# A hybrid linear-attention and mixture-of-experts decoder step: the samples' old and new states regrouped for fewer TensorE instructions

**Trace summary.** How to read it: one execution, slowest core, us unless ns; L and a number is a source line. 1 busy time by engine, 2 the same in 40 slices (tenths; PEclk the granted TensorE clock), 3 DMA queues, 4 the chain that set the end, 5 groups by cost and what they waited for, 6 DMA issues and landing times.

```text
span 1240.8 us, 15101 instructions
## 1 busy us (share of the span) xinstructions
PE 1163.3 (94%) x6229; PEld 641.3 (52%) x6229; DVE 468.7 (38%) x811; ACT 253.4 (20%) x420; POOL 29.9 (2%) x48
## 2 busy tenths in 40 slices
PE   8999999999999997998898979989988998999995
PEld 7999999988444432443353324333433443343333
DVE  4676565665723231313132323222231322332226
ACT  4643434411201111111111111011101110110113
POOL 0000110200000000000000000000000000000001
PEclk9999999999999998999898989999998998999998
DMA  9735544691799999999999999999999999999995
GB/s 371 261 102 213 179 149 153 254 364 69 280 427 410 412 426 432 431 428 434 429 435 428 435 428 434 430 433 431 431 434 428 435 428 435 429 434 424 428 427 206
DMA packets 27242, 453.50 MB, mean 365 GB/s; under 512 B 3341, under 2 KB 3469, under 8 KB 8248
## 3 DMA queue, kind: packets, MB, share of 16 engines
q1 hardware_dynamic: 17424, 271.75, 53.0%
q10 hardware_dynamic: 5840, 167.91, 31.5%
q0 software_dynamic: 3936, 13.25, 3.2%
HBM read 446.70 MB, written 6.31 MB: 365 GB/s over the span
## 4 chain that ended last, share of the span: by engine, by line
PE 62%; DMA 30%; DVE 4%; ACT 1%; issue 1%; SPq 0%; DVEq 0%; ACTq 0%
PE bank L1161 24%; DMA ring<-in_w_gu 22%; PE bank L788 12%; PE bank L1187 11%; DMA arena<-in_w_gu 3%; PE bank L1211 3%; PE bank L1134 3%; DMA ring<-in_w_last 3%; DMA ring<-in_w_down 2%; PE bank L845 2%; PE bank L878 1%; DMA arena<-in_w_gk 1%; PE bank L937 1%; PE bank L924 1%; PE bank L857 1%
## 5 line engine op out<-in xcount | busy, mean ns | idle before, releaser
L1161 PE MATMUL bank<-ring,arena 128*64 128x512 f32 x1504 | 343.5, 611 | 40.2 <-DMA ring<-in_w_gu 40.0
L1161 PEld LDWEIGHTS bank<-ring,arena 128*64 128x64 f32 x1504 | 110.8, 141 | 250.2 <-issue 218.4
L788 PE MATMUL bank<-arena_r,ring_r 128*128 128x320 f32 x832 | 179.2, 316 | 1.4 <-DVE ring_r L1749 1.4
L1187 PE MATMUL bank<-ring,arena 128*64 128x512 f32 x752 | 171.1, 597 | 0.1
L2161 DVE SCALAR_TENSOR_TENSOR arena_r<-bank,arena,arena_r 64x512 fp32r<-64x512 f32 x62 | 46.5, 749 | 273.2 <-ACT arena_r L1619 272.8
L1161 PE MATMUL bank<-arena 128*64 128x512 f32 x544 | 127.0, 620 | 15.6 <-DMA arena<-in_w_gu 15.6
L788 PEld LDWEIGHTS bank<-arena_r,ring_r 128*128 128x128 f32 x832 | 136.2, 188 | 2.7 <-DVE ring_r L1749 1.7
L2126 DVE COPY arena<-bank 128x512 f32<-128x512 f32 x32 | 22.1, 691 | 275.7 <-PE bank L1161 275.7
L1607 ACT ACTIVATE arena<-bank 128x512 f32<-128x512 f32 x32 | 19.1, 598 | 420.2 <-PE bank L1161 420.2
L1187 PEld LDWEIGHTS bank<-ring,arena 128*64 128x64 f32 x752 | 50.5, 136 | 92.9 <-issue 89.9
L1161 PEld LDWEIGHTS bank<-arena 128*64 128x64 f32 x544 | 38.8, 143 | 92.9 <-issue 75.7
(11 more groups left out here) (309 smaller groups left out, 964.9 us busy)
## 6 DMA issues: line engine op xcount, KB each, us to landing
ring<-in_w_gu SPq DMA_DIRECT2D x24, 4096.0 KB, 23.4
ring<-in_w_down ACTq DMA_DIRECT2D x15, 4096.0 KB, 24.3
ring<-in_w_gu ACTq DMA_DIRECT2D x15, 4096.0 KB, 32.6
ring<-in_w_gu SPq DMA_DIRECT2D x16, 2048.0 KB, 13.5
ring<-in_w_mix SPq DMA_DIRECT2D x31, 1024.0 KB, 5.2
arena<-in_w_gu SPq DMA_DIRECT2D x7, 4096.0 KB, 23.3
ring<-in_w_down SPq DMA_DIRECT2D x11, 2048.0 KB, 28.8
arena<-in_w_gu SPq DMA_DIRECT2D x10, 2048.0 KB, 13.2
```

Of the source, the lines that this page charges most:

```text
L788: last = mm(o[:, 0:NT], w[a][:, c, f0:f0 + 128], rhs[b][:, c, :], start=c == 0 and a + b == 0, stop=c == chunks - 1 and a == 1)
L1161: last = mm(ex[i][side * CAP:(side + 1) * CAP, :], xgt[:, 2 * j + c, block * CAP:(block + 1) * CAP], w[:, c, i * D + side * 512:i * D + (s ...
L1187: last = mm(ex[4][side * CAP:(side + 1) * CAP, :], actt[:, 4 * j + c, :], w[:, c, side * 512:(side + 1) * 512], start=j == 0 and c == 0, s ...
```

**Timings so far.**

| what | value |
|---|---|
| time, median of 3 runs | 1243.48 us (1242.36 to 1243.64) |
| profiled execution, own time | 1242.72 us |
| its span in the profile | 1240.8 us |
| busy: TensorE, VectorE, ScalarE | 1163.3, 468.7, 253.4 us |
| chain that ended last | PE 62%, DMA 30%, DVE 4%, ACT 1%, issue 1% |
| mean DMA rate over the span | 365 GB/s |

**Task.**

```python
def step(s, inp):
    qc, kc, vc, gc = inp
    b = jnp.cumsum(gc, axis=1)
    b_ref = b[:, C // 2:C // 2 + 1]
    a = jnp.einsum('bihd,bjhd->bhij', qc * jnp.exp(b - b_ref), kc * jnp.exp(b_ref - b))
    a = jnp.where(mask, a, 0.0)
    o = (jnp.einsum('bhij,bjhv->bihv', a, vc)
         + jnp.einsum('bihd,bhdv->bihv', qc * jnp.exp(b), s))
    b_last = b[:, -1]
    s = (jnp.exp(b_last)[..., None] * s
         + jnp.einsum('bjhd,bjhv->bhdv', kc * jnp.exp(b_last[:, None] - b), vc))
    return s, o
```

**Change tried.** For each head:

- Old states times q: 16 float32 matmuls of 128 x 128 weights (the state) and 8 columns become 8 matmuls (os) whose weights are q of 32 tokens (four samples) and whose 256 columns are a state; each writes 32 partitions of one bank, so every sample's state meets the tokens of its whole group of four. ScalarE copies that bank to SBUF (old_out), and 4 matmuls of 32 columns turn it and pick each token's own sample, with a strided view of the identity as the selector (own_rows). They stand between the passes of g(2h+1), which wait for the copy (old_ready).
- Samples' new states: keys and values are packed for each group of four samples in 96 rows (keys high, high, low against values high, low, high, the first two swapped in the second group), so that one pass per sample stands where two passes of 128 rows stood; the product low times low is no longer taken. The masked keys are built in two operations instead of one.
- Chunk states times q: the 6 matmuls stand one by one between the passes of the samples' new states instead of after a times v.
- kv: the two row halves alternate.

Once, before the heads: the products a are taken in their 64 x 64 diagonal blocks, with 5 masked copies instead of 12; ScalarE copies the samples' turned keys in four pieces and VectorE takes their low part in two.

```diff
             + [x for h in range(HEADS) for x in
-               [("o", h, 0), ("o", h, 1), ("g", 2 * h), ("kv", h, 0), ("kv", h, 1), ("g", 2 * h + 1)]
+               [("os", h), ("g", 2 * h), ("kv", h, 0), ("kv", h, 1), ("o", h, 0), ("o", h, 1), ("g", 2 * h + 1)]
                + [("kvs", h, i) for i in range(4)] + [("ga", 2 * h), ("ga", 2 * h + 1), ("rms", h)]]
...
 for _name, _n in (("ident", 128), ("ones", 128), ("pmask", 128), ("smask", 64), ("upto", 128),
-                  ("iota64", 64), ("iota32", 32), ("bmask", B), ("rcnt", 64)):
+                  ("iota64", 64), ("iota32", 32), ("bmask", 4), ("rcnt", 64)):
     CST[_name] = (NCST, _n)
...
     put("iota32", np.arange(32))
-    put("bmask", p[:, None] % NS // L == np.arange(B))
+    put("bmask", p[:, None] % 32 // L == np.arange(4))
     t = np.arange(16)
...
         o_parts = (reg_r(VR, 8 * NT, 8), reg_r(OT, 8 * NT, 8))
+        group_mask = ar_r[0:96, CONST + CST["bmask"][0]:CONST + CST["bmask"][0] + 4]
         pg = (reg_r(QR, 4 * NT, 4), reg_r(KLT, 4 * NT, 4))
...
         sq = reg(QE, 2 * NT, 2)
+        old_out = sq[:, :, 0:2 * 128].rearrange("p v (g n) -> p v g n", g=2)
+        own_rows = ar[:, CONST:CONST + 160].rearrange("p (j k) -> p j k", k=40)[:, :, 0:8]
         rms = reg(RMS, NT)
...
         klm = reg_r(KR, B * DK, B)
-        klt_s = ar_r[:, KLT + 1024:KLT + 1536]
+        klt_s = (ar_r[:, KLT + 1024:KLT + 1536],
+                 ring_r[:, XLOW:XLOW + 2, :].rearrange("p s n -> p (s n)")[:, KC * NT + 1024:KC * NT + 1536])
         v_s = [ring_r[:, XLOW:XLOW + 2, :].rearrange("p s n -> p (s n)")[:, KC * NT + 512 * i:KC * NT + 512 * (i + 1)]
...
         sq_ready = sem("sq_ready")
+        old_ready = sem("old_ready")
         ot_ready = sem("ot_ready")
...
                 for c in range(chunks):
-                    if between is not None:
-                        between(c)
+                    if between is not None and c % 2:
+                        between(c // 2)
                     for a, b in THREE:
...
                 for h in range(HEADS):
-                    last = mm(o[0:n, h * n:(h + 1) * n], ke[:, h, t0:t0 + n], qe[:, h, t0:t0 + n], start=True, stop=True)
+                    for p0 in range(0, n, C):
+                        at = h * n + p0
+                        last = mm(o[p0:p0 + C, at:at + C], ke[:, h, t0 + p0:t0 + p0 + C], qe[:, h, t0 + p0:t0 + p0 + C],
+                                  start=True, stop=True)
                 last.then_inc(full(("a", t))[0], 1)
...
             for h in range(HEADS):
-                outs = [claim(("o", h, vc)) for vc in range(2)]
                 pe.wait_ge(ss_in[h], 16)
-
-                def old_states(vc):
-                    def one(b):
-
-                        s0 = NP + b * L
-                        mm(outs[vc][:, s0:s0 + L], ss_st[h % 2][:, b, vc * 128:(vc + 1) * 128],
-                           q[:, h, s0:s0 + L], start=b == 0, stop=False, skip_group_check=True)
-                    return one
-                weights_times("g", 2 * h, xt, between=old_states(0))
+                o = claim(("os", h))
+                for g in range(2):
+                    for j in range(4):
+                        last = mm(o[32 * j:32 * j + 32, g * DV:(g + 1) * DV], q[:, h, NP + 32 * g:NP + 32 * g + 32],
+                                  ss_st[h % 2][:, 4 * g + j, :], start=True, stop=True)
+                last.then_inc(full(("os", h))[0], 1)
+                weights_times("g", 2 * h, xt)
                 if h == 0:
                     pe.wait_ge(klt_ready, 3)
                     pe.wait_ge(v_ready, 1)
-                for half in range(2):
-                    o = claim(("kv", h, half))
-                    for c2 in range(2):
+                pair = [claim(("kv", h, half)) for half in range(2)]
+                for c2 in range(2):
+                    for half in range(2):
                         p0 = half * C
-                        last = mm(o[:, c2 * DV:(c2 + 1) * DV], klt[p0:p0 + C, c2, h * 128:(h + 1) * 128],
+                        last = mm(pair[half][:, c2 * DV:(c2 + 1) * DV], klt[p0:p0 + C, c2, h * 128:(h + 1) * 128],
                                   v[p0:p0 + C, c2, h * DV:(h + 1) * DV], start=True, stop=True)
-                    last.then_inc(full(("kv", h, half))[0], 1)
-                weights_times("g", 2 * h + 1, xt, between=old_states(1))
+                        if c2 == 1:
+                            last.then_inc(full(("kv", h, half))[0], 1)
+                outs = [claim(("o", h, vc)) for vc in range(2)]
+                pe.wait_ge(old_ready, h + 1)
+
+                def old_states(i):
+
+                    vc, g = divmod(i, 2)
+                    s0 = NP + 32 * g
+                    mm(outs[vc][:, s0:s0 + 32], old_out[:, vc, g, :], own_rows, start=g == 0, stop=False,
+                       skip_group_check=True)
+                weights_times("g", 2 * h + 1, xt, between=old_states)
                 if h == 0:
...
                            start=False, stop=False, skip_group_check=True)
-                    for c in range(1, NP // C):
-                        last = mm(o[:, c * C:(c + 1) * C], sp_st[:, h % 2, c - 1, vc * 128:(vc + 1) * 128],
-                                  q[:, h, c * C:(c + 1) * C], start=False, stop=c == NP // C - 1,
-                                  skip_group_check=True)
-                    last.then_inc(full(("o", h, vc))[0], 1)
+                def chunk_state(vc, c):
+
+                    done = mm(outs[vc][:, (c + 1) * C:(c + 2) * C], sp_st[:, h % 2, c, vc * 128:(vc + 1) * 128],
+                              q[:, h, (c + 1) * C:(c + 2) * C], start=False, stop=c == 2, skip_group_check=True)
+                    if c == 2:
+                        done.then_inc(full(("o", h, vc))[0], 1)
                 pe.wait_ge(klm_ready, h + 1)
                 pe.wait_ge(vs_ready, h + 1)
                 for i in range(4):
                     o = claim(("kvs", h, i))
                     for half in range(2):
-                        for a in range(2):
-                            last = mm(o[:, half * DV:(half + 1) * DV], klm[:, 2 * i + half, :], v_s[h % 2][:, a, :],
-                                      start=a == 0, stop=a == 1)
+                        last = mm(o[:, half * DV:(half + 1) * DV], klm[0:96, 2 * i + half, :], v_s[h % 2][0:96, i // 2, :],
+                                  start=True, stop=True)
+                        if i < 3:
+                            chunk_state(*divmod(2 * i + half, 3))
                     last.then_inc(full(("kvs", h, i))[0], 1)
...
                 act.wait_ge(*full(("kt", t)))
-                A(klt[:, t, :] if t < 2 else klt_s[0:NS, :], bank(("kt", t))[0:n, :], ACT.Copy).then_inc(klt_ready, 1)
+                if t < 2:
+                    A(klt[:, t, :], bank(("kt", t))[0:n, :], ACT.Copy).then_inc(klt_ready, 1)
+                    continue
+                for g in range(2):
+                    for p0 in (0, 32):
+                        last = A(klt_s[g][p0:p0 + 32, :], bank(("kt", t))[32 * g:32 * g + 32, :], ACT.Copy)
+                last.then_inc(klt_ready, 1)
             act.wait_ge(klt_ready, 3)
...
                     act.wait_ge(*full(("kvs", h - 2, 3)))
-                for p0 in (0, NS):
-                    last = A(v_s[h % 2][p0:p0 + NS, 0, :], v[0:NS, 2, h * DV:(h + 1) * DV], ACT.Copy)
+                own = v[0:NS, 2, h * DV:(h + 1) * DV]
+                A(v_s[h % 2][0:NS, :, :], own.unsqueeze(1).broadcast_to([NS, 2, DV]), ACT.Copy)
+                for g in range(2):
+                    last = A(v_s[h % 2][NS:NS + 32, g, :], own[32 * g:32 * g + 32, :], ACT.Copy)
                 last.then_inc(vs_high, 1)
+                act.wait_ge(*full(("os", h)))
+                if h:
+                    act.wait_ge(*full(("rms", h - 1)))
+                A(old_out, bank(("os", h))[:, :].rearrange("p (g v n) -> p v g n", g=2, v=2), ACT.Copy).then_inc(old_ready, 1)
+                act.wait_ge(old_ready, h + 1)
+                act.sem_inc(freed(("os", h)), 1)
                 for i in (2 * h, 2 * h + 1):
...
                 m = cst("pmask" if t < 2 else "smask", p=n).bitcast(i32)
-                for h in range(HEADS):
-                    last = V.copy_predicated(at_[0:n, t, h * n:(h + 1) * n], m, bank(("a", t))[0:n, h * n:(h + 1) * n])
+                for p0 in range(0, n, C):
+                    rows = slice(p0, p0 + C)
+                    dst, src = [x.rearrange("p (h i) -> p h i", h=HEADS)[:, :, p0:p0 + C]
+                                for x in (at_[rows, t, 0:HEADS * n], bank(("a", t))[rows, 0:HEADS * n])]
+                    last = V.copy_predicated(dst, m[rows, p0:p0 + C].unsqueeze(1).broadcast_to([C, HEADS, C]), src)
                 last.then_inc(at_ready, 1)
             dve.wait_ge(at_ready, 3)
             for t in range(3):
                 dve.sem_inc(freed(("a", t)), 1)
             dve.wait_ge(klt_ready, 3)
             dve.wait_ge(*full(("kt", 2)))
```

(20 more changed lines are left out.)

**Effect.** Run time went up by 0.86%.

| | before | changed |
|---|---|---|
| time, median of 4 runs | 1243.56 us (1242.36 to 1244.29) | 1253.11 us (1252.33 to 1256.26) |
| profiled execution, own time | 1242.72 us | 1256.26 us |
| its span | 1240.8 us | 1254.3 us |

The ratio is 1.0086, 95% interval 1.0074 to 1.0098: slower by about 10 us, where 3.9 us faster was forecast.

The account below looks back on a forecast made before the run. The four heads bind on TensorE, with an equally long second path to VectorE's prompt states. 4 x (1.0 - 0.1) = 3.6, with 0.3 for kv and a products 3.9: 1243.5 - 3.9 = 1239.6 us, range 1236.5 to 1242.5.

Parts of the forecast that it names:

- What the removal is worth: Samples' new states, behind TensorE's wait: 16 passes (1.97 us) fall to 8, about 1.0 us less a head, counting in full.
- the smaller terms: VectorE's second key operation adds perhaps 0.1 us a head; the kv and a products save 0.3 us.
- The 0.3 us put on the kv and a products: Saving added for the kv and a products to the four heads' 3.6 us, making 3.9 us.
- The old-state products: TensorE ahead of line 924: 1.87 us twice a head replaced by 1 to 2 plus 0.9, so 1 to 2 less.
- VectorE's path: Second path, from ga's weights on ScalarE to VectorE's four prompt states: as long as TensorE's, with nothing on it shortened.
- In the first head VectorE was to be some 2 us later: ScalarE's four key copies in the first head delay VectorE some 2 us, about covered by the freed slack.
- The step that failed: At line 924 TensorE waits about 2 us longer for VectorE; the time freed ahead of it was counted as nothing.
- The strongest way to the other side: 32-column passes run serially, 3.6 us a head; longer ScalarE queue adds 1.5 against 1.0 saved: 1245.5 us; slower had chance 0.07.
- The mixer's delay: Experts' loads keep the DMA at 0.99, but first slots follow the mixer's progress, so an earlier mixer moves the whole stream.

**Why the prediction failed: idle time was counted as free.**

The change made the kernel slower because it left TensorE idle for about 2 us in each of the four heads, and the clock fell to 1.2 GHz during or soon after every one of these waits. With the wait filled by passes whose result nobody reads, and nothing else altered, the kernel took 1238.82 us instead of 1253.39: the idle time itself cost 14.6 us, nearly four times what the change saves.

- **What the removal is worth** was forecast at 1.0 us a head for eight new-state passes fewer, 3.9 us in all with the smaller terms, and this held where TensorE did not stand idle. With the clock at full speed, a times v, chunk states and new states took 4.57 us instead of 5.53, and the filled kernel was 0.9968 of the kernel before (0.9957 to 0.9980), 3.8 us faster. With only the new states packed into eight passes, the old states left as before and the output banks taken after kv, the kernel took 1239.18 us against 1242.80. The 0.3 us put on the kv and a products was not measured by itself: kv took 1.06 us instead of 1.07, and the a products 1.54 instead of 2.39, ahead of the first head's wait, where that too became idle time.
- **The old-state products** were estimated at 1 to 2 us a head with q as the weights, for which no row of the kernel before stood; they took 1.00 (16 passes). With the four turned matmuls TensorE needed 11.58 us from the rms pass to its wait (134.50 to 146.08) instead of 13.13 (127.11 to 140.24), so 1.55 us were freed, inside the 1 to 2 us forecast.
- **VectorE's path was seen.** The prediction read from the chain of waits that VectorE's prompt states are ready no earlier than before, so that TensorE would wait about 2 us longer. It waited 1.90 us in each of three heads and 2.56 in the first, against 0.17 before. The path itself came out at 13.5 us from the rms pass to a times v (134.50 to 147.98), against 13.3 before (127.11 to 140.41); 0.1 longer was forecast. In the first head VectorE was to be some 2 us later, covered by the freed time: a times v started there at 89.40 us instead of 89.28.
- **The step that failed** is the next one. For the time in which TensorE would stand idle the prediction wrote "I count nothing": its sum took the freed time as lost and no more. But the work behind a wait runs at the clock that the wait leaves: granted 1.00 up to 150.0 us in the third head, 0.50 from there until between 156 and 158. Head by head, from one a times v to the next, it took 28.0 to 29.5 us where the filled kernel took 24.84 to 24.89.
- **That idle time alone suffices** was shown in the kernel before: with VectorE slowed until TensorE waited 2.0 us in three heads, it took 1258.08 us instead of 1242.80, of which the longer waits themselves are 5.7. The clock fell in those three heads and held in the first, which waited 0.2 us. That the new, thin passes (96 rows, or 64 columns) alone do not suffice is shown by the filled kernel, where they ran at clock 1.00.
- **The strongest way to the other side** was put at 1245.5 us, by serial 32-column passes and a longer ScalarE queue. Neither came: the passes took 1.00 us instead of the 3.6 that it supposed, and no wait for the copied old states shows. The result came by a way that the prediction did not name.
- **The mixer's delay went through to the end in full**, as forecast with the other sign: the experts' first arena loads were issued 13.3 us later and the span was 13.5 us longer.

The Trainium skill describes such a case on its page "TensorE: Matmul & The Clock Gate", section "HAM oscillation — how this bites in real kernels": waits between bursts of matmuls put the clock back to half speed, so that each burst starts slow. This case's trace agrees: 0.50 granted in all four heads of the changed kernel behind idle stretches of 1.9 to 2.6 us, and 1.00 when they were filled. By that rule the four waits cost their slow stretches as well, which the changed kernel with and without the filling puts at 14.6 us. The trace differs from the page in two things: the waits of the page's example last about 3 to 5 us, where 1.90 us were enough here, and only in the first head was the clock at half when work resumed; in the other three it fell up to 2.0 us later.

What stays open: with only the old-state products changed, and waits of about 1.6 us in three heads, the time ran from 1243.65 to 1254.53 us, so the fall does not come with the same price in each execution; which of the three waits cost little in the shorter ones is not known. How short a wait must be to leave the clock alone was not measured as such. In profiled executions 0.4 us did and 0.89 us once did not. With the new states packed and two output banks filled late, waits of about 0.4, 0.6 and 0.9 us close together let the clock fall in three heads and left it at 1.00 in the fourth. All waits under 1 us at which it fell had thin passes close by, so whether these make a shorter wait enough is open too.

**What to carry to other kernels.**

Where the chain of waits shows a second engine's path just as long as TensorE's, taking work off TensorE ahead of their meeting point buys only idle time, and idle time there is not free: look at the granted clock behind the wait, not only at the wait. Shorten the other path first (not tried here), or put other useful work of TensorE into the gap; here even useless passes were worth 14.6 us. Work removed behind the meeting point pays nearly in full where the wait stays short: with 0.96 us less to do there, a head took 24.88 us instead of 25.72.

**What the runs showed of the hardware.**

- TensorE's granted clock fell from 1.00 to 0.50 (2.4 to 1.2 GHz) with idle stretches of 1.65 to 2.56 us, though the engine was busy up to each of them: 27.60 of the 29.50 us that end with the third head's wait, the other 1.90 being the wait itself. A head took 3.1 to 4.6 us more by it (28.00 to 29.50 us against 24.89 with the gap filled); in the kernel before with longer waits it was 3.2 a head beside the waits.
- The moment of the fall differed. In the first head the clock was at 0.50 when work resumed at 89.40 us. In the third the passes of a times v, 147.98 to 150.05, still ran at 1.00, and those from 150.05 on at 0.50. In the second and the fourth it fell during a times v.
- Matmuls of 32 weight columns and 256 float32 columns, each to its own 32 partitions, took 1.00 us for 16 passes, 63 ns a pass, where passes with 64 x 128 weights and the same 256 columns (kv) took 1.06 us for 8.
